# Turning attention probabilities: transposes against plain fp32 products in two column halves

### What is the reference?

```python
def hybrid_mixer(x, w_in, b_in, sinks, w_a, w_b, w_c, w_out, rel_bias):
    ...
    o_a = dilated_attention(...)        # 3 groups of 4 heads, windows of 128 keys
    o_b = window_gqa_with_sinks(...)    # 8 query heads, 2 key heads
    o_c = forgetting_attention(...)     # 4 heads, full causal
    g = jax.nn.sigmoid(gates.astype(jnp.float32)).astype(x.dtype).reshape(Bsz, S, 3, D_MODEL)
    merged = g[:, :, 0] * (o_a @ w_a) + g[:, :, 1] * (o_b @ w_b) + g[:, :, 2] * (o_c @ w_c)
    return merged @ w_out

def memory_cross_attention(x, mem, w_q, w_kv, w_o):
    ...
    p = jax.nn.softmax(jnp.einsum('bshd,bmhd->bhsm', q, k).astype(jnp.float32), axis=-1)
    o = jnp.einsum('bhsm,bmhd->bshd', p.astype(v.dtype), v).reshape(Bsz, S, X_HEADS * HEAD_DIM)
    return o @ w_o
```

### What was edited?

Each 128x128 block is turned by two plain fp32 matmuls in place of one transpose: the weights are 64 columns of the block, the moving operand is the identity, and the results go to partitions 0 to 63 and 64 to 127 of PSUM. The same is done for the reciprocals, and for the probabilities of cross-attention, which use the same function. The semaphores count two per group instead of one, one for each half. All else is as before.

```diff
+            def turn_halves(bank, c, src):
+
+                for m0 in (0, DH):
+                    yield pe.matmul(ps[m0:m0 + DH, bank, c * P:(c + 1) * P], src[:, m0:m0 + DH], ident[:, :], start=True, stop=True)
+
             def turn_probs(n):
 ...
                 for c, at in enumerate(offs):
-                    ins = pe.transpose(ps[:, 4 + n % 2, c * P:(c + 1) * P], prob_at(kind, at, P), ident[:, :])
-                ins.then_inc(pt_ps, 1)
+                    for ins in turn_halves(4 + n % 2, c, prob_at(kind, at, P)):
+                        if c == len(offs) - 1:
+                            ins.then_inc(pt_ps, 1)
 
             def turn_recip(k):
 ...
                 for t in range(TT):
                     cols = slice(t * P, (t + 1) * P)
-                    ins = pe.transpose(ps[:, acc_bank(2 * k + 2), cols], qk[:, T_WIDE + k % 2, cols], ident[:, :])
-                ins.then_inc(recip_ps, 1)
+                    for ins in turn_halves(acc_bank(2 * k + 2), t, qk[:, T_WIDE + k % 2, cols]):
+                        if t == TT - 1:
+                            ins.then_inc(recip_ps, 1)
```

More of the change, by code:

```diff
@@ L788, in widen @@
                 if k - 2 >= N_AH:
-                    pool.wait_ge(recip_ps, k - 2 - N_AH + 1)
+                    pool.wait_ge(recip_ps, 2 * (k - 2 - N_AH + 1))
                 pool.tensor_copy(qk[:, T_WIDE + k % 2, :].rearrange("p (t h d) -> p t h d", t=TT, h=2),
@@ L858, in pt_drain @@
                     j, g = group_list[n]
-                    act.wait_ge(pt_ps, n + 1)
+                    act.wait_ge(pt_ps, 2 * (n + 1))
                     if n >= PT_SLOTS:
@@ L872, in recip_copy @@
             def recip_copy(k):
-                act.wait_ge(recip_ps, k - N_AH + 1)
+                act.wait_ge(recip_ps, 2 * (k - N_AH + 1))
                 act.wait_ge(acc_dve, k - 1)
@@ L1205, in pt_drain @@
                     j, g = group_list[n]
-                    dve.wait_ge(pt_ps, n + 1)
+                    dve.wait_ge(pt_ps, 2 * (n + 1))
                     if n >= PT_SLOTS:
```

### Where does the old version spend its time?

How to read it: one execution, slowest core, us unless ns; L and a number is a source line. 1 busy time by engine, 2 the same in 40 slices (tenths; PEclk the granted TensorE clock), 3 DMA queues, 4 the chain that set the end, 5 groups by cost and what they waited for, 6 DMA issues and landing times.

```text
span 899.4 us, 11672 instructions
## 1 busy us (share of the span) xinstructions
PE 881.8 (98%) x4579; PEld 734.5 (82%) x4579; DVE 423.9 (47%) x795; ACT 293.0 (33%) x548; POOL 53.1 (6%) x75
## 2 busy tenths in 40 slices
PE   9999999999999999999999889999999999999996
PEld 9988898877578888888889579888888888888885
DVE  3344347778533534344757793433333334322344
ACT  3112167139642222222425643222222222111221
POOL 2100000162200000000010010000000000000001
PEclk9999999999999999999999999999999999999999
DMA  7524521320013222226605102222222224233221
GB/s 270 160 94 131 127 95 42 124 94 2 1 41 100 94 94 93 93 93 234 227 8 188 47 4 91 93 94 93 93 93 93 93 93 140 95 97 107 105 89 71
DMA packets 70023, 89.89 MB, mean 100 GB/s; under 512 B 2701, under 2 KB 61911, under 8 KB 69983
## 3 DMA queue, kind: packets, MB, share of 16 engines
q1 hardware_dynamic: 69599, 88.92, 30.4%
q0 software_dynamic: 384, 0.43, 0.3%
HBM read 86.81 MB, written 2.52 MB: 99 GB/s over the span
## 4 chain that ended last, share of the span: by engine, by line
PE 95%; DVE 2%; ACT 1%; issue 1%; POOL 0%; DVEq 0%; POOLq 0%; ACTq 0%
PE ps L1592 28%; PE ps L1594 28%; PE ps L1593 28%; PE ps L1729 3%; PE ps L1800 3%; PE ps L1764 2%; PE ps L1629 1%; PE ps L2072 1%; PE ps L2073 1%; PE ps L2074 1%; PE ps L1651 1%; ACT probx L850 0%; DVE xt_lo L1091 0%; PE ps L1773 0%; ACT ptx L864 0%
## 5 line engine op out<-in xcount | busy, mean ns | idle before, releaser
L1592 PE MATMUL ps<-xt_hi,w_hi 128*128 128x512 f32 (+1 forms) x712 | 274.4, 385 | 1.9 <-DVE xt_lo L1091 1.6
L1594 PE MATMUL ps<-xt_lo,w_hi 128*128 128x512 f32 (+1 forms) x712 | 273.6, 384 | 0.0
L1593 PE MATMUL ps<-xt_hi,w_lo 128*128 128x512 f32 (+1 forms) x712 | 273.6, 384 | 0.0
L1592 PEld LDWEIGHTS ps<-xt_hi,w_hi 128*128 128x128 f32 x712 | 133.8, 188 | 29.0 <-DVE xt_lo L1091 1.9
L1594 PEld LDWEIGHTS ps<-xt_lo,w_hi 128*128 128x128 f32 x712 | 133.8, 188 | 26.7
L1593 PEld LDWEIGHTS ps<-xt_hi,w_lo 128*128 128x128 f32 x712 | 133.8, 188 | 26.2
L828 ACT CAST w_hi<-raw 128x1024 fp32r<-128x1024 f32 (+1 forms) x59 | 60.9, 1037 | 185.8 <-PE ps L1594 174.2
L1085 DVE TENSOR_TENSOR w_lo<-raw,w_hi 128x1024 fp32r<-128x1024 f32 (+1 forms) x59 | 71.4, 1213 | 93.8 <-ACT w_hi L828 93.5
L1548 DVE TENSOR_TENSOR w_lo<-raw,w_hi 128x1024 fp32r<-128x1024 f32 x40 | 48.9, 1222 | 79.1 <-ACT w_hi L1044 79.1
L1369 DVE TENSOR_TENSOR w_lo<-raw,w_hi 128x1024 fp32r<-128x1024 f32 x30 | 36.7, 1224 | 91.5 <-ACT w_hi L970 91.5
L1044 ACT CAST w_hi<-raw 128x1024 fp32r<-128x1024 f32 x40 | 41.9, 1047 | 78.8 <-PE ps L1594 78.8
(11 more groups left out here) (256 smaller groups left out, 1268.8 us busy)
## 6 DMA issues: line engine op xcount, KB each, us to landing
raw<-in_w_in SPq DMA_DIRECT2D x24, 1024.0 KB, 5.0
raw<-in_w_ffn_in SPq DMA_DIRECT2D x22, 1024.0 KB, 4.9
raw<-in_w_ffn_out SPq DMA_DIRECT2D x11, 1024.0 KB, 4.9
raw<-in_w_mix_out SPq DMA_DIRECT2D x4, 1024.0 KB, 4.9
x_nat<-in_x SPq DMA_DIRECT2D x4, 512.0 KB, 5.7
raw<-in_w_branch_b SPq DMA_DIRECT2D x4, 512.0 KB, 4.0
resid<-in_x SPq DMA_DIRECT2D x1, 2048.0 KB, 9.8
raw<-in_w_xkv SPq DMA_DIRECT2D x2, 1024.0 KB, 5.2
```

The lines of the kernel that those rows point to most:

```text
L1592: pe.matmul(dst, a_hi, b_hi, start=start, stop=False)
L1593: pe.matmul(dst, a_lo, b_hi, start=False, stop=False)
L1594: return pe.matmul(dst, a_hi, b_lo, start=False, stop=stop)
```

### How fast was the old version?

| what | value |
|---|---|
| median of 3 runs | 903.64 us (901.27 to 903.97) |
| profiled execution | 901.11 us, span 899.4 us |
| TensorE (PE) busy | 881.8 us, 98% of the span |
| VectorE (DVE) busy | 423.9 us, 47% |
| ScalarE (ACT) busy | 293.0 us, 33% |
| TensorE's share of the chain that ended last | 95% |
| granted TensorE clock | 0.998 of full speed |

### Did it help?

Change in run time: +1.6%.

The change made the kernel slower: 916.92 us (916.68 to 917.43, 5 runs) against 903.64 us (901.27 to 903.97, 5 runs), a ratio of 1.0159 with a 95% interval from 1.0143 to 1.0176. The difference of the medians is 13.3 us, well clear of the spread of the runs. The profiled execution of the changed kernel took 917.18 us, 16.1 us more than the profiled one of before.

A forecast was written before the change was run, and what follows sets the result against it. TensorE was taken to bound the kernel in self-attention: 18 us for dearer blocks less 4.8 us for vanished shape changes, net about 13 us, plus 1 us in cross-attention, gave 918 us, from 911 to 928.

The forecast's parts named there:

- What bounds the stretch: In self-attention, about 191 to 251 us, waits run from one TensorE group to the next, so turning costs count nearly one to one.
- The price of a block: In self-attention, each of 180 turned blocks takes TensorE 0.21 us instead of 0.11, adding 18 us.
- The fear that twice as many short weight loads would not hide: On TensorE, twice as many short weight loads may not hide behind 128 columns each, pushing the time upwards; no separate size.
- the forecast's way to a faster kernel: On TensorE, both halves together take only 0.11 us, so only vanished shape changes count: about 899 us; chance of faster 0.07.
- The changes of shape: In self-attention, 32 tile-shape changes between turns and products by V vanish at 0.15 us each, removing 4.8 us.
- Cross-attention: In cross-attention, 32 more blocks add 3.2 us, mostly hidden behind ScalarE's exponentials and copies; 1 us counted as added.

### Why was the prediction right in direction and size, and where it missed?

The forecast was 918 us, from 911 to 928, as about 13 us more in self-attention and 1 us more in cross-attention. The main cause of the slowdown is shown: a plain fp32 product by the identity occupies TensorE twice as long as a transpose of the same block, 0.218 to 0.222 us against about 0.11, and self-attention has 180 such blocks on a chain that is TensorE nearly from end to end. With plain products of full width in place of the transposes, and nothing split, the kernel took 923.57 us, 20.4 above the 903.17 of before measured beside it. The split into halves then takes back some 6.6 us, mostly because the shape of the tile changes less often. What remains, 916.92 against 903.64 us, is the 13.3 us measured.

- **What bounds the stretch.** The chain of waits was taken to be TensorE's, so that turns count nearly one to one. Right: of the 16.0 us by which the traced span grew (899.4 to 915.4), 15.3 lie in self-attention (60.05 to 75.35).
- **The price of a block.** It was put at 0.21 us in place of 0.11, read from products by V that run two halves side by side. The trace has 0.218 (eight in 1.75 us), and a product of full width 0.222. Right in kind, and a little undersized: with 180 blocks the difference of 0.108 is 19.4 us where the forecast had 18. A plain product leaves two records of about 0.11 us where a transpose leaves one. The number of columns in the weights does not set that step: it is 0.111 us with 128 columns, and 0.109 for one half of 64 columns by itself, seen where all lower halves of a group were put ahead of the upper ones. Whether the second product or the second weight load takes the time was not isolated. The fear that twice as many short weight loads would not hide did not come true, as the halves are no dearer than the full width, and the forecast's way to a faster kernel, both halves in 0.11 us, is out. The Trainium skill, "TensorE: Matmul & The Clock Gate", section "Terms", calls the transpose mode four times faster for fp32. Here, against a plain fp32 product of the same block, the factor is 2.0 (0.222 against 0.11), and the measurement decides.
- **The changes of shape.** Some 32 of them (between tiles of 128x128 and of 128x64) at 0.15 us, 4.8 us, were expected to vanish. The traces bear this out: turns behind products by V show nothing over, products by V behind turns fall from 0.80 to 0.65 us, and 19.4 - 15.3 leaves 4.1 us given back. The first trace of before has 29 such changes, which makes 0.14 us each. The Trainium skill, "TensorEngine Tiling (Array Packing)", section "Tiling Modes", says that changing the mode, and not merely the tile, drains the engine. The trace agrees, with 0.14 to 0.2 us for each change.
- **Cross-attention.** This step missed. One microsecond was added because the longer turns were thought to hide mostly behind exponentials and copies. Where the clock held, they do: cross-attention took 18.35 us with the change, and 17.90 in the trace of before that the forecast had read. But in other executions with transposes TensorE's clock fell to half there, after the lull in which it waits for the exponentials, and the same stretch took 18.80 us in a second trace of the kernel before, and 20.25 in the changed kernel with the transposes put back there; against these the change wins 0.45 and 1.9 us, so the sign was wrong for them. In all four traces with plain products in this place (the change, the halves in cross-attention alone, the products of full width, and the halves with all lower ones of a group first) the clock held. With the transposes put back in cross-attention alone, the changed kernel took 918.08 us, 1.2 more than the change; with the halves in cross-attention alone, the kernel took 901.88 us, no slower than before.

So two errors of 2 to 3 us nearly cancelled: self-attention grew by 15.3 us and not 13, and the rest by 13.3 - 15.3 = -2 us and not 1. That the sum came within 1.1 us of the measured 916.92 is in part luck, as the median of before moves with the mix of its executions: it was 903.64 us beside the change, and 903.17 and 901.08 in two other sets of runs. The mean granted clock of the 20 runs in these two sets fits the fall as the reason. The 7 shortest, at 900.83 to 901.12 us, had 0.998, and the 9 longest, at 903.17 to 904.45, had 0.994, the same as the traced run of the changed kernel in which the clock fell for 6.8 us. That the fall lies in cross-attention in these nine as well was not traced.

What keeps the clock up with plain products was not isolated. Ahead of the two falls TensorE had been busy 0.25 of 2.50 us and 0.22 of 1.50. In the trace of before in which the clock held it had been busy 0.15 of 2.40, and with products of full width 0.22 of 1.50. So the lull alone does not decide it from one execution to the next.

### What carries over to other kernels?

Read the price of an operation as the step between neighbours in groups of different size on the chain, and price the change of tile shape as what is left over: here 0.11 us for a transpose of 128x128 in fp32, 0.218 for a plain product in two halves, 0.14 to 0.2 for a change. Avoiding changes of shape pays only if the operation that avoids them is not dearer by more than they cost: eight blocks cost 0.86 us more and saved two changes, about 0.3 us. Where a stage waits on another engine, read its clock in more than one trace before pricing it.

### What was not expected of the hardware?

- In cross-attention the granted clock of TensorE fell to 0.50 in two of three traces with transposes there, for about 3.4 and 6.8 us (worked out from the mean clock of the stretches shown). Eight transposes behind products by V took 1.90 us in the fall, and 1.02 at full clock. Self-attention took 60.05 us in both traces of the kernel before; they differ in cross-attention, by 0.90 us, and ahead of self-attention, by 0.47.
- With all lower halves of a group put ahead of its upper halves, eight blocks took 2.35 us, against 1.75 with the halves alternating and 3.5 expected if nothing ran side by side. The records of the upper half begin at 221.750 us, before the last three of the lower half have started, so part of the overlap stays.
